# Conformer-style odd mixers on eight cores: layer-norm statistics and the first output projection one step later

**Profiler page.** One profiled execution on the slowest core, in us unless ns is written; L12 is line 12 of the kernel. 1 busy time (PEld: TensorE's weight loads), 2 busy tenths in 40 slices (PEclk: granted clock), 3 DMA queues, 4 the chain that ended last, 5 costly groups with the idle time before them and its releaser, 6 DMA issues.

```text
span 3178.5 us, 46051 instructions; the slowest of 8 cores (3163.0 to 3178.5 us)
## 1 busy us (share of the span) xinstructions
PE 3013.6 (95%) x15862; PEld 1433.2 (45%) x15862; DVE 1780.7 (56%) x2778; ACT 935.0 (29%) x1604; POOL 585.9 (18%) x490
## 2 busy tenths in 40 slices
PE   6889999999788999999999999999988899999998
PEld 3334444444334444444444445454443444455444
DVE  5777533347436774333588774333664567543347
ACT  3443111123442331111243431111335323211123
POOL 2243000013321230000240330000332113100012
PEclk9999999999999999999999999999999999999999
DMA  9023214031352113031130313032025303113003
GB/s 220 13 33 49 36 18 55 1 54 29 79 103 42 27 29 54 1 55 27 27 59 11 50 32 54 1 55 44 10 53 108 70 14 54 27 27 54 14 14 120
DMA packets 112718, 144.71 MB, mean 46 GB/s; under 512 B 10384, under 2 KB 84496, under 8 KB 112240
## 3 DMA queue, kind: packets, MB, share of 16 engines
q0 software_dynamic: 79520, 107.47, 20.7%
q1 hardware_dynamic: 32976, 34.30, 4.0%
HBM read 204.96 MB, written 11.45 MB: 68 GB/s over the span
## 4 chain that ended last, share of the span: by engine, by line
PE 75%; DVE 11%; issue 5%; POOL 3%; ACT 2%; DMA 2%; SPq 0%; DVEq 0%; ACTq 0%; POOLq 0%
PE ps L759 30%; PE ps L739 28%; PE ps L550 8%; DVE h_sb L1104 3%; PE ps L639 3%; DVE ws L1479 3%; POOL acc L1579 2%; PE ps L660 2%; PE ps L579 1%; PE ps L676 1%; PE ps L650 1%; DMA ring<-w_in_odd 1%; DMA ws<-ws 1%; DVE x_sb L1116 1%; POOL accb L1579 1%
## 5 line engine op out<-in xcount | busy, mean ns | idle before, releaser
L759 PE MATMUL ps<-ws,ring 128*128 128x512 bf16 (+4 forms) x5120 | 1055.8, 366 | 12.1 <-DVE ws L1479 5.5
L739 PE MATMUL ps<-h_sb,ring 128*128 128x512 bf16 (+4 forms) x5120 | 1046.6, 365 | 9.2 <-DVE ws L1289 3.6
L1116 DVE TENSOR_TENSOR x_sb<-ps,x_sb 128x512 f32<-128x512 f32 (+4 forms) x880 | 516.9, 645 | 623.7 <-PE ps L759 608.8
L1043 ACT ACTIVATE ws<-ps 128x512 f32<-128x512 f32 (+4 forms) x640 | 363.0, 567 | 1377.9 <-PE ps L739 1335.7
L759 PEld LDWEIGHTS ps<-ws,ring 128*128 128x128 bf16 x5120 | 499.6, 98 | 555.6 <-issue 35.6
L739 PEld LDWEIGHTS ps<-h_sb,ring 128*128 128x128 bf16 x5120 | 502.1, 98 | 541.5 <-issue 12.9
L1479 DVE TENSOR_TENSOR ws<-ws 128x512 bf16<-128x512 f32 (+4 forms) x640 | 499.4, 781 | 418.3 <-ACT ws L1043 417.6
L550 PE MATMUL ps<-h_sb,ring 128*128 128x512 bf16 (+6 forms) x2240 | 473.3, 367 | 16.8 <-DMA ring<-w_in_odd 8.3
L550 PEld LDWEIGHTS ps<-h_sb,ring 128*128 128x128 bf16 x2240 | 216.7, 98 | 260.7 <-issue 39.8
L1104 DVE SCALAR_TENSOR_TENSOR h_sb<-x_sb,ptab_sb,nrs 128x512 bf16<-128x512 f32 (+5 forms) x328 | 319.7, 998 | 25.9 <-ACT nrs L839 25.8
L1579 POOL TENSOR_TENSOR acc<-acc,sqb 128x512 f32<-128x512 f32 (+4 forms) x220 | 298.4, 1356 | 143.4 <-ACT sqb L805 122.3
(11 more groups left out here) (137 smaller groups left out, 1198.1 us busy)
## 6 DMA issues: line engine op xcount, KB each, us to landing
ring<-w_ff POOLq DMA_DIRECT2D x64, 1024.0 KB, 10.3
ws<-ws SPq DMA_DIRECT2D x128, 135.0 KB, 2.8
ring<-w_in_odd POOLq DMA_DIRECT2D x10, 1024.0 KB, 12.1
yT<-x_sb SPq DMA_DIRECT2D x8, 1024.0 KB, 4.1
ring<-w_in_even POOLq DMA_DIRECT2D x6, 1024.0 KB, 15.7
x_sb<-xin POOLq DMA_DIRECT2D x3, 2048.0 KB, 49.6
ring<-w_out_even POOLq DMA_DIRECT2D x4, 1024.0 KB, 30.0
ring<-w_out_odd POOLq DMA_DIRECT2D x4, 1024.0 KB, 14.3
```

Of the source, the lines that this page charges most:

```text
L739: ins = pe.matmul(PS(b, n), lhsT=RA(s, k, c % 4), rhs=hs(k, c0, n), start=(k == 0), stop=(k == KC - 1))
L759: ins = pe.matmul(PS(bs[o - o0], n), lhsT=RB(s, k % 4, o), rhs=ACTB(k, n), start=(k == 0), stop=(k == KC - 1))
L1043: act.activation(out=RT(q, n), in_=PS(bank[(l, "1", p, j, c)], n), func=AF.Relu).then_inc(*AEV.inc((l, "relu", p, j, c)))
L1116: dve.tensor_tensor(out=xs(o, c0, n), in0=PS(bank[(l, *name, "mm", j, o)], n), in1=xs(o, c0, n), op=ALU.add).then_inc(*XUP.inc((l, *name, ...
```

**Timings so far.**

| | before |
| --- | --- |
| time, median of 3 | 3180.08 us |
| span of the profiled execution | 3178.5 us |
| TensorE busy | 3013.6 us (95%) |
| VectorE busy | 1780.7 us (56%) |
| ScalarE busy | 935.0 us (29%) |
| GpSimd busy | 585.9 us (18%) |
| mean granted TensorE clock, die 0 / die 1 | 0.984 / 0.985 |

**Task.**

```python
def layer_norm(x, g, b):
    mu = jnp.mean(xf, axis=-1, keepdims=True)
    xc = xf - mu
    y = xc * lax.rsqrt(jnp.mean(xc * xc, axis=-1, keepdims=True) + EPS)
    return (y * g + b).astype(x.dtype)

def odd_mixer(h, hist_c, hist_d, w_in, w_out, c_conv_w, c_conv_b, c_ln_g, c_ln_b, d_conv_w):
    z = h @ w_in
    c_in = z[..., :C_WIDTH] * jax.nn.sigmoid(z[..., C_WIDTH:2 * C_WIDTH])
    c_ext = jnp.concatenate([hist_c, c_in], axis=1)
    c = causal_dwconv(c_ext, c_conv_w) + c_conv_b          # width 31
    c = jax.nn.silu(layer_norm(c, c_ln_g, c_ln_b))
    ...
    d_ext = jnp.concatenate([hist_d, gate_c * xt], axis=1)
    d = gate_b * causal_dwconv(d_ext, d_conv_w)            # width 3
    y = jnp.concatenate([c, d], axis=-1) @ w_out
```

**Modification.** For tile j (0 to 4) the mean's matmul `s1` moves on TensorE from the end of step 5 + 4j to the end of step 6 + 4j; the variance's matmul `s2` moves from step 7 + 4j, behind its projections, to step 8 + 4j, ahead of them; `w1` starts at step 9 + 4j instead of 8 + 4j. On VectorE `centre` moves to step 7 + 4j and `normalise` to step 8 + 4j, ahead of `cin`. On ScalarE the squares move to step 7 + 4j and now stand ahead of that step's sigmoid, where they stood behind it; the reciprocal deviation stands ahead of the sigmoid too, silu behind it, and three copies out of PSUM of the next tile behind silu (two before). The norm of tile 4 (`mix`, 4) moves from step 5 to step 6, and the pools of PSUM banks grow one step later. No operation is added or dropped.

```diff
--- before.py
+++ after.py
@@ -695,14 +695,16 @@
             for s in range(3, 40):
                 if s == 6:
                     set_pool([0, 1, 2, 3])
-                if s == 20:
+                if s == 21:
                     set_pool(range(6))
-                if s == 22:
+                if s == 23:
                     set_pool(range(8))
                 if 3 <= s < 6:
                     c_proj(l, s)
                 if 3 <= s < 22:
                     conv(l, s - 2)
+                if s >= 8 and (s - 8) % 4 == 0 and (s - 8) // 4 < NT:
+                    ln_sum(l, "s2", (s - 8) // 4)
                 j, g = conv_tile(s % 20)
                 if 6 <= s < 20:
                     c_proj(l, s)
@@ -710,18 +712,16 @@
                     proj(l, "Dc", j, g, D0[l], AEV, (l, "gc", j, g))
                     proj(l, "Dx", j, g, D0[l], DMX, (l, "din", j, g))
                     proj(l, "Db", j, g, OUT0[l], DMX, (l, "dout", j, g))
-                if s >= 7 and (s - 7) % 4 == 0 and (s - 7) // 4 < NT:
-                    ln_sum(l, "s2", (s - 7) // 4)
-                if 8 <= s < 28:
-                    jj, part = conv_tile(s - 8)
+                if 9 <= s < 29:
+                    jj, part = conv_tile(s - 9)
                     w1(l, jj, range(2 * part, 2 * part + 2))
                 if s >= 25:
                     jj, part = conv_tile(s - 25)
                     w2(l, jj, range(2 * part, 2 * part + 2))
-                if s == 5:
+                if s == 6:
                     norm(l, "mix", 4)
-                if s >= 5 and (s - 5) % 4 == 0 and (s - 5) // 4 < NT:
-                    ln_sum(l, "s1", (s - 5) // 4)
+                if s >= 6 and (s - 6) % 4 == 0 and (s - 6) // 4 < NT:
+                    ln_sum(l, "s1", (s - 6) // 4)
                 if s == 33:
                     norm(l, "ffn", 0)
                 if s == 38:
@@ -990,28 +990,32 @@
                     rstd(l, "mix", 3)
                 if s == 3:
                     conv_out(l, 0, 0)
-                if 3 <= s < 22 and (s < 6 or (s - 2) % 4 >= 2):
+                tail = (s - 8) // 4 if s >= 8 and (s - 8) % 4 == 0 and (s - 8) // 4 < NT else None
+                if 3 <= s < 6 or s > 6 and (s - 5) % 4 == 0 and s < 22:
                     conv_out(l, *conv_tile(s - 2))
+                if s >= 7 and (s - 7) % 4 == 0 and (s - 7) // 4 < NT:
+                    centred_squares(l, (s - 7) // 4)
+                if tail is not None:
+                    ln_rstd(l, tail)
                 if 3 <= s < 20:
                     sig(l, j, g)
                 elif s >= 20:
                     gc(l, j, g)
+                    if s != 20:
+                        tap0(l, j, g)
+                if tail is not None:
+                    for gg in range(4):
+                        silu(l, tail, gg)
+                    if tail + 1 < NT:
+                        for gg in range(3):
+                            conv_out(l, tail + 1, gg)
+                if s == 20:
                     tap0(l, j, g)
                 if 2 <= s < 5:
                     for k in range(3 * s - 6, min(3 * s - 3, KC)):
                         square_k(l, "mix", 4, k)
-                if s == 5:
+                if s == 6:
                     rstd(l, "mix", 4)
-                if s >= 6 and (s - 6) % 4 == 0 and (s - 6) // 4 < NT:
-                    centred_squares(l, (s - 6) // 4)
-                if s >= 7 and (s - 7) % 4 == 0 and (s - 7) // 4 < NT:
-                    jj = (s - 7) // 4
-                    ln_rstd(l, jj)
-                    for gg in range(4):
-                        silu(l, jj, gg)
-                    if jj + 1 < NT:
-                        conv_out(l, jj + 1, 0)
-                        conv_out(l, jj + 1, 1)
                 if 29 <= s < 33:
                     square_k(l, "ffn", 0, 2 * (s - 29))
                     square_k(l, "ffn", 0, 2 * (s - 29) + 1)
@@ -1432,18 +1436,18 @@
         def odd(l):
             for s in range(40):
                 j, g = conv_tile(s % 20)
-                if s >= 6 and (s - 6) % 4 == 0 and (s - 6) // 4 < NT:
-                    centre(l, (s - 6) // 4)
+                if s >= 7 and (s - 7) % 4 == 0 and (s - 7) // 4 < NT:
+                    centre(l, (s - 7) // 4)
+                if s >= 8 and (s - 8) % 4 == 0 and (s - 8) // 4 < NT:
+                    normalise(l, (s - 8) // 4)
                 if 3 <= s < 20:
                     cin(l, j, g)
                 elif s >= 20:
                     gated(l, j, g)
-                if s >= 7 and (s - 7) % 4 == 0 and (s - 7) // 4 < NT:
-                    normalise(l, (s - 7) // 4)
                 if s >= 20:
                     taps(l, j, g)
-                if 8 <= s < 28:
-                    jj, part = conv_tile(s - 8)
+                if 9 <= s < 29:
+                    jj, part = conv_tile(s - 9)
                     add_x(l, ("W1",), jj, range(2 * part, 2 * part + 2))
                 if s >= 25:
                     jj, part = conv_tile(s - 25)
@@ -1660,8 +1664,8 @@
                     norm(l, "mix", 4)
                 if s >= 5 and (s - 5) % 4 == 0 and (s - 5) // 4 < NT:
                     ln_sum(l, "s1", (s - 5) // 4)
-                if s >= 6 and (s - 6) % 4 == 0 and (s - 6) // 4 < NT:
-                    ln_sum(l, "s2", (s - 6) // 4)
+                if s >= 7 and (s - 7) % 4 == 0 and (s - 7) // 4 < NT:
+                    ln_sum(l, "s2", (s - 7) // 4)
                 if s in (6, 10, 14):
                     load(1)
                 if s == 20:
```

**Outcome.** The kernel now needs 0.63% more time.

The changed kernel took 3198.02 us (median of 11 runs) against 3180.08 us before: a ratio of 1.0063, 95% interval 1.0046 to 1.0080, so it is 0.6% slower, some 20 us. Ratios leave out the runs in which half of the chip or all of it ran at a lower clock; where many did, the ratio or the profiled span stands here instead of the median.

What follows compares the result with a forecast made beforehand. TensorE, busy for 95% of the span, was taken to bound the kernel. 3180 us less 23 for removed waits, less 4 for half-clock restarts, plus 8 for new delays gave 3161 us, range 3146 to 3179.

Steps and rivals of the forecast that it cites:

- What bounds the kernel: Whole kernel: TensorE is busy for 95% of the span, so only its idle time and half-clock matmuls can be won.
- What the change removes: Layer norm waits of TensorE in the two odd mixers: of 35.5 us about 12 stay and about 23 go.
- The three waits named: Odd mixers, TensorE: 20.8 us for GpSimd's sums, 9.7 us in w1, 5.0 us for a bank the mean's matmul holds.
- The first tile's second sum: First tile of each odd layer: new order leaves the chain about 7.4 us, so 2 to 3 us of wait remain.
- The last tile's: Second sum of the last tile: as much wait left as at the first, where 3.04 us stood before.
- The squares ahead of the sigmoid: ScalarE, odd mixers: chain between a tile's two sums becomes about 8 us, with some 9.6 us available in later tiles.
- the last term: Odd mixers: delayed sigmoids, later shifts and the bank squeeze in step 20 together take back about 8 us.
- the bank squeeze in step 20: Step 20 of the odd mixers: claimed to cost time, counted within the joint 8 us without a size of its own.
- The clock: TensorE: half-clock restarts behind the removed gaps give perhaps 4 us more.
- The rival path that was named: Both odd layers: silu and three copies between sigmoids, cin late, convolution waits about 3 us per tile; 3188 us, no separate chance.

**Why the prediction was wrong.**

The prediction was 3161 us within 3146 to 3179; the kernel took 3198 us. The main cause of the slowdown is that the convolution's shift copies now start together with the 1024 KB weight loads: with those three loads per odd layer cut to 256 or 128 KB the changed kernel took 3172.12 us instead of 3198.02, while the same cut in the kernel before gained only about 6 us (3174.41 us, a single run). The 20 us between the two gains are as much as the slowdown, so without the collisions the new order is not slower than the old. Nor is it then 19 us faster, as forecast, but only 2 to 3 us: other waits that the new order adds use up what it saves.

- **What bounds the kernel** was right: TensorE is busy for 95% of the span in both kernels, and the difference lies in its waits in the odd mixers. From the first convolution matmul to the MLP, layer 1 took 308.9 us before and 318.4 after, layer 3 296.7 and 303.3 (medians of eight cores); the 1238 us between them grew by 1.8 us.
- **What the change removes** was right, and a little under-sized. The three waits named, 35.5 us together, were to fall to about 12 us. Left are 7.2 us (GpSimd's sums); `w1`'s wait of 9.7 us and the bank's of 5.0 us are gone. The first tile's second sum was to keep 2 to 3 us and waited not at all in either layer, but there is luck in that: ahead of it the convolution had waited 4.80 us for its copies (in layer 1), and with the loads cut the sum did wait, 1.37 us. The last tile's was to keep about 3 us and waited 3.63 us.
- **The squares ahead of the sigmoid** shortened the chain between a tile's two sums as forecast, to about 8 us: for tile 2 of layer 1, GpSimd's last addition ended 8.0 us after the start of the first sum (899.25 to 907.29 us), where it took 12.8 us before. TensorE came to the second sum only at 915.47 us, and it had no wait of its own.
- **The step that failed is the last term**, 8 us for "sigmoids delayed by table switches, later shifts and the bank squeeze in step 20". The waits that grew are 28.6 us for the shift copies (8.0 to 36.6), 5.7 us for the bank that the late multiplication holds, 7.6 us for the bank in step 20 and 6.5 us for the weights of D: 48.4 us. The wait for D's weights was in no term. The shift's part has a cause that the prediction did not have, beside the late sigmoid that it did have: with the loads cut, 13.4 us of it were left where the kernel before, cut the same way, had 1.3 us. So the order itself makes about 12 us of that wait, and the rest goes with the loads. The diff leaves GpSimd's weight loads at their steps and moves the second sum past them, so a load now follows the first sum. And since the last three copies out of PSUM now come in one run, that first sum ends, and the load goes out, just when the late sigmoid lets the shift copies go: at 856.73 and 856.89 us. The copies then took 8.3 us to land instead of 2.8, and the convolution waited 5.76 us.
- **Either of two repairs brings the whole loss back**, smaller loads or an earlier sigmoid. With the three copies out of PSUM put behind the sigmoid and the loads whole, the shift copies shown went out 3.95 us ahead of the load, and the kernel took 0.9994 of the time of before (0.9977 to 1.0011). Its wait for the copies fell by only 4.3 us (31.3 to 27.0, means of eight cores over both layers), as the load met the next copies; the waits for the bank that the late multiplication holds and for that of D's product fell by 9.7 us together, and TensorE's busy time by some 8.6 us. So the late sigmoid costs time in other waits too. How far the two costs overlap is open: no run had both repairs.
- **The place of the loads.** With the loads moved one step earlier in the kernel before, and nothing else, it became slower by 0.33% (0.19 to 0.47). With the loads put one step later in the changed kernel, behind the second sum again, nothing came back that could be told (1.0057, 1.0013 to 1.0101): there they met the copies of another step, one convolution waiting 8.81 us.
- **The clock** was to give back 4 us and took some instead. The granted clock in 785 to 1115 us fell from 0.97 to 0.94, and TensorE was busy 4.6 us longer for the same matmuls: after a wait of 5.76 us a convolution took 3.60 us instead of 1.91. That is the lower of its two levels, 1.2 GHz instead of 2.4. The Trainium skill ("TensorE: Matmul & The Clock Gate", section "What's actually happening") names idle time as what leads to that level, and the trace agrees. Waits at the sums, at most 4.3 us long, were traded for waits at the convolution of up to 5.8 us.
- **The rival path that was named**, a late sigmoid and a convolution that waits about 3 us for its shift in every tile, for 3188 us, had the direction: there are 12 such waits, of 3 us on average. But the late sigmoid alone does not make them, since with the loads cut they came to 13.4 us in all. And the time of 3188 us was left outside the range, which ended at 3179.
- **Step 20**, where D's projections begin, stays open in part. With ScalarE's first tap of the width-3 convolution put ahead of silu there, and the load of two blocks of D's weights ahead of the second sum of tile 3, little came back (1.0047, 1.0030 to 1.0064, where the change has 1.0063, 1.0046 to 1.0080): the wait for the sums grew from 7.2 to 13.0 us, and one of 8.9 us appeared in the first output projection.

**What to carry to other kernels.**

When work is moved between steps, list the DMAs that stay where they are, and ask which small transfer, with a reader waiting for it to land, a large load will now stand in front of. Compare each small copy's issue to landing with its undisturbed time, and judge the slack of its reader by the time under load, here up to 10 us and not 2.8 us. To test for such a collision, shrink the load and keep the order, in both kernels: moving it can land it on the next copy. And when the repair of one cause brings the whole loss back, do not take it for the only one: here the repair of another did so too.

**What the runs showed of the hardware that was not expected.**

Four SBUF-to-SBUF copies of 135 KB, issued by SP 0.16 us behind a load of 1024 KB from GpSimd, landed after 4.1 to 9.2 us instead of 2.6 to 2.9 us; 0.55 us behind another load the first three took 9.5 to 10.4 us. Issued 3.95 us ahead of the load they were not slowed at all (2.6 to 2.8 us), and behind a load cut to 128 KB they took 3.3 to 3.5 us. The slowed copies of the first load were under way for up to 9.2 of its 12.8 us. The profile's DMA view shows the two queues meanwhile: from 857 to 861 us they moved only 0.22 MB together, 0.14 MB of it copies; from 861 to 865 us it was 0.72 MB, but 0.56 MB of that belonged to the load and 0.16 MB to the copies. Why the first four microseconds moved so little, and why the copies then had so small a share, no run here shows.
